# A hybrid decoder step: cached key pages turned by VectorE, one log-forget suffix for all batches, prompt attention laid between the pages

**Trace summary.** How to read it: one execution, slowest core, us unless ns; L and a number is a source line. 1 busy time by engine, 2 the same in 40 slices (tenths; PEclk the granted TensorE clock), 3 DMA queues, 4 the chain that set the end, 5 groups by cost and what they waited for, 6 DMA issues and landing times.

```text
span 3283.3 us, 63238 instructions
## 1 busy us (share of the span) xinstructions
PE 3108.0 (95%) x26547; PEld 2866.0 (87%) x26547; DVE 1454.4 (44%) x2121; ACT 1089.4 (33%) x1630; POOL 174.6 (5%) x274
## 2 busy tenths in 40 slices
PE   7998999999999999889999989899999999899998
PEld 7888999999966666689999884789999888899998
DVE  3546444333451211254442499664432454644422
ACT  3433222232275444442222341532222343322222
POOL 1001000014000000010000100010000100100001
PEclk9998999999989999899999999999999999999999
DMA  4133233323215999722333220222332213333331
GB/s 115 58 103 109 85 89 96 90 67 78 77 68 201 376 388 392 289 69 85 89 98 89 64 64 13 59 71 84 89 99 83 65 58 103 111 89 89 95 93 46
DMA packets 472464, 368.11 MB, mean 112 GB/s; under 512 B 24745, under 2 KB 436830, under 8 KB 472316
## 3 DMA queue, kind: packets, MB, share of 16 engines
q1 hardware_dynamic: 459248, 349.25, 33.1%
q10 hardware_dynamic: 11020, 16.22, 1.4%
q0 software_dynamic: 2048, 0.53, 0.2%
HBM read 348.68 MB, written 17.26 MB: 111 GB/s over the span
## 4 chain that ended last, share of the span: by engine, by line
PE 81%; DVE 11%; ACT 5%; issue 2%; POOL 2%; DMA 0%; SPq 0%; ACTq 0%; POOLq 0%; DVEq 0%
PE acc L832 62%; PE acc L1382 3%; DVE big L2287 3%; PE acc L1351 2%; PE acc L1423 2%; PE acc L864 2%; DVE h_lo L1680 1%; POOL xT L812 1%; ACT mix L2767 1%; DVE wsp L1632 1%; DVE yT L1648 1%; PE acc L943 1%; DVE big L1708 1%; PE acc L1366 1%; PE acc L1404 1%
## 5 line engine op out<-in xcount | busy, mean ns | idle before, releaser
L1632 DVE TENSOR_TENSOR wsp<-ring,wsp 128x1024 fp32r<-128x1024 f32 (+1 forms) x360 | 467.4, 1300 | 1098.9 <-ACT wsp L2394 1098.7
L832 PE MATMUL acc<-h_hi,wsp 128*128 128x272 f32 x5376 | 896.7, 289 | 3.2 <-ACT rstd L2451 3.2
L832 PE MATMUL acc<-h_lo,wsp 128*128 128x272 f32 x4320 | 897.3, 289 | 0.0
L2394 ACT ACTIVATE wsp<-ring 128x1024 fp32r<-128x1024 f32 (+1 forms) x360 | 401.8, 1117 | 1378.3 <-PE acc L832 1305.2
L832 PEld LDWEIGHTS acc<-h_hi,wsp 128*128 128x128 f32 x5376 | 758.0, 189 | 3.5 <-issue 3.5
L832 PEld LDWEIGHTS acc<-h_lo,wsp 128*128 128x128 f32 x4320 | 685.9, 190 | 0.0
L832 PE MATMUL acc<-i_hi,wsp 128*128 128x272 f32 x2560 | 439.6, 293 | 21.1 <-DVE wsp L1632 13.4
L832 PE MATMUL acc<-g_hi,wsp 128*128 128x272 f32 x2640 | 439.5, 288 | 0.0
L832 PEld LDWEIGHTS acc<-i_hi,wsp 128*128 128x128 f32 x2560 | 370.0, 193 | 24.5 <-issue 18.7
L832 PEld LDWEIGHTS acc<-g_hi,wsp 128*128 128x128 f32 x2640 | 371.7, 188 | 0.0
L832 PE MATMUL acc<-g_lo,wsp 128*128 128x272 f32 x1320 | 272.1, 288 | 0.0
(11 more groups left out here) (407 smaller groups left out, 3242.0 us busy)
## 6 DMA issues: line engine op xcount, KB each, us to landing
ring<-in_ffn_w SPq DMA_DIRECT2D x176, 512.0 KB, 3.9
mix<-in_cache_fox_v SPq DMA_DIRECT2D x96, 512.0 KB, 9.3
mix<-in_cache_fox_k SPq DMA_DIRECT2D x92, 512.0 KB, 8.6
ring<-in_ffn_w SPq DMA_DIRECT2D x64, 704.0 KB, 4.4
big<-in_cache_fox_k SPq DMA_DIRECT2D x32, 512.0 KB, 7.9
big<-in_cache_fox_v SPq DMA_DIRECT2D x32, 512.0 KB, 12.8
ring<-in_conv_w SPq DMA_DIRECT2D x24, 512.0 KB, 3.9
ring<-in_gla_wr SPq DMA_DIRECT2D x16, 512.0 KB, 3.6
```

The source lines that it names most:

```text
L832: last = pe.matmul(acc[:, bank + h, 0:HALF], wsp[:, s, w, k * P:(k + 1) * P], rhs[:, k0 + k, h * HALF:(h + 1) * HALF], start=start and k = ...
L1632: dve.tensor_tensor(wsp[:, s, 1, 0:tiles * P], ring[:, slot, 0:tiles * P], wsp[:, s, 0, 0:tiles * P], ALU.subtract).then_inc(wlo_done, 1)
L2394: act.activation(wsp[:, slot % SPLITS, 0, 0:tiles * P], ring[:, slot, 0:tiles * P], ACT.Copy)\
```

**Starting point.**

| | before |
|---|---|
| time, median of 3 runs (lowest to highest) | 3283.85 us (3281.36 to 3288.21) |
| span of the profiled execution | 3283.3 us |
| PE busy | 3108.0 us (95%) |
| DVE busy | 1454.4 us (44%) |
| ACT busy | 1089.4 us (33%) |
| POOL busy | 174.6 us (5%) |
| moved by DMA | 368.11 MB, mean 112 GB/s |

**Reference program.**

```python
def fox_prompt(x, wq, wk, wv, wf, bf, wo):
    ...
        logits = (jnp.einsum('bqhd,bkhd->bhqk', qb, k).astype(jnp.float32) * FOX_SCALE
                  + cb[..., :, None] - cum[:, :, None, :])
        logits = jnp.where(pb[:, None] >= k_pos[None, :], logits, NEG_INF)
        p = jax.nn.softmax(logits, axis=-1).astype(v.dtype)
        return jnp.einsum('bhqk,bkhd->bqhd', p, v)
...
def fox_sample(x, k_pool, v_pool, lf_pool, page_table, wq, wk, wv, wf, bf, wo):
    ...
    k_past = k_pool[page_table].reshape(b, -1, FOX_HEADS, FOX_DH)
    v_past = v_pool[page_table].reshape(b, -1, FOX_HEADS, FOX_DH)
    ...
    suffix = (lax.cumsum(lf_all, axis=1, reverse=True) - lf_all).transpose(0, 2, 1)
    logits = (jnp.einsum('bqhd,bkhd->bhqk', q.astype(k_all.dtype), k_all).astype(jnp.float32) * FOX_SCALE
              + suffix[:, :, None, :] - suffix[:, :, p_len:, None])
    ...
    o = jnp.einsum('bhqk,bkhd->bqhd', p, v_all).reshape(b, n, FOX_HEADS * FOX_DH).astype(x.dtype)
```

**Change tried.**

- Key pages are no longer transposed by TensorE. Each page is loaded by four DMAs of 32 partitions, with rows of 256 elements (1 KB), so that VectorE can transpose 32x32 blocks in place, two instructions for a pair of pages.
- TensorE takes the turned pair directly, with 256 columns to a matmul.
- The log-forget suffix of all 8 sequences is made once (32 matmuls into four banks, copied by ScalarE); each pair of pages adds its part with four matmuls against a selection matrix.
- ScalarE, not VectorE, copies the scores out of PSUM; VectorE takes their maximum per 512 columns.
- Pages use four slots of a pair each, and loads begin before the prompt attention. The 66 prompt steps stand between the pairs of pages: nine or so for each sequence. The prompt's values are transposed first.
- The prompt attention has two pairs of score banks in place of four, and one in place of three. The output weights are loaded when the last value page has been used.
- The sequence loops are unrolled on the compute engines.

```diff
+        PAIR_SLOTS = 4
+
+        def page(slot, s):
+
+            return part(M0 + (2 * slot + s) * D, D)
+
+        def page_pair(slot):
+
+            return part(M0 + 2 * slot * D, 2 * D).rearrange("p (n d k) -> p d n k", d=8, k=32)
...
+        suffix = yflat[:, LFN:LFN + KEYS]
...
+        qz = rflat[:, RS:RS + 512].rearrange("p (b d n) -> p b d n", b=2, d=8)
+        pick = rflat[:, RS + 512:RS + 512 + 2 * P].rearrange("p (b n) -> p b n", b=2)
+        z = rflat[:, 2 * RS:2 * RS + KEYS + NS]
+        ptb = (rstd[:, 0:512], rflat[:, 2 * RS + KEYS + NS:2 * RS + KEYS + NS + 512])
...
+                def keys_in(slot, numbers):
+
+                    for s, number in enumerate(numbers):
+                        for dq in range(4):
+                            sp.dma_start(page(slot, s)[32 * dq:32 * (dq + 1), :].rearrange("p (t c) -> p t c", t=4),
+                                         cache_k[0, ds(number, 1)].rearrange("a (t j) h d -> j (a t) (h d)", j=32)
+                                         [:, :, dq * 256:(dq + 1) * 256]).then_inc(page_in[2 * slot + s], 16)
+
+                def values_in(slot, numbers):
+
+                    for s, number in enumerate(numbers):
+                        sp.dma_start(page(slot, s), cache_v[0, ds(number, 1)].rearrange("a p h d -> p (a h d)"))\
+                          .then_inc(page_in[2 * slot + s], 16)
 
                 numbers = page_numbers(0)
-                eight(0, cache_k, numbers, 0, None, 0)
+                sp.wait_ge(nat_out, 16 * PT)
+                keys_in(0, numbers[0:2])
+                sp.wait_ge(v_turned, 1)
+                for g in range(1, K_HALF):
+                    if g >= PAIR_SLOTS:
+                        sp.wait_ge(pair_used, g - PAIR_SLOTS + 1)
+                    keys_in(g % PAIR_SLOTS, numbers[2 * g:2 * g + 2])
+                with sp.Fori(0, DB - 1) as b:
+                    numbers = page_numbers(b + 1)
+                    for g in range(4):
+                        sp.wait_ge(pair_used, b * UNITS + (K_HALF + g - PAIR_SLOTS + 1))
+                        keys_in(g % PAIR_SLOTS, numbers[2 * g:2 * g + 2])
+                    numbers = page_numbers(b)
+                    for v in range(8):
+                        sp.wait_ge(pair_used, b * UNITS + (K_HALF + 4 + v - PAIR_SLOTS + 1))
+                        values_in(v % PAIR_SLOTS, numbers[2 * v:2 * v + 2])
+                    numbers = page_numbers(b + 1)
+                    for g in range(4, K_HALF):
+                        sp.wait_ge(pair_used, b * UNITS + (K_HALF + 8 + g - PAIR_SLOTS + 1))
+                        keys_in(g % PAIR_SLOTS, numbers[2 * g:2 * g + 2])
+                numbers = page_numbers(DB - 1)
+                for v in range(8):
+                    sp.wait_ge(pair_used, value_pair(DB - 1, v) - PAIR_SLOTS + 1)
+                    values_in(v % PAIR_SLOTS, numbers[2 * v:2 * v + 2])
                 sp.wait_ge(pv_out, PAIRS)
-                sp.nop()
-                eight(1, cache_k, numbers, 1, None, 0)
-                eight(0, cache_k, page_numbers(1), 0, page_turned, 0)
-                after_k(0)
-                with sp.Fori(0, DB - 2) as b:
-                    eight(0, cache_k, page_numbers(b + 2), 0, v_used, b * NPAGES + 8)
-                    after_k(b + 1)
-                numbers = page_numbers(DB - 1)
-                eight(0, cache_v, numbers, 0, v_used, (DB - 2) * NPAGES + 8)
-                eight(1, cache_v, numbers, 1, page_turned, (DB - 1) * NPAGES + 8)
+                sp.wait_ge(pair_used, UNITS * DB)
                 load_out(w_view(fox_wo[0]))
 
...
+            def forget_suffix():
+
+                pe.wait_ge(later_done, 1)
+                for c in range(4):
+                    wait_banks((c,))
+                    for g in range(4 * c, 4 * c + 4):
+                        dst = acc[:, c, (g % 4) * PAGE:(g % 4 + 1) * PAGE]
+                        pe.matmul(dst, lf[:, g].rearrange("p b h -> p (b h)"), strict[:], start=True, stop=False,
+                                  skip_group_check=True)
+                        last = pe.matmul(dst, later[:, g].rearrange("p b h -> p (b h)"), ones[:], start=False, stop=True,
+                                         skip_group_check=True)
+                    last.then_inc(suffix_full, 1)
+                    t.out[c] += 1
+
...
+            def prompt_rows(i):
+
+                m, q = divmod(i, PT)
+                bank, n, at = 2 * (i % 2), (q + 1) * P, slice(q * P, (q + 1) * P)
+                if q == 0:
+                    pe.wait_ge(split_lo, 2 * m + 3)
+                if i >= 2:
+                    pe.wait_ge(rows_out, 2 * (i - 1))
+                for k, (a, b) in enumerate(((q_hi, k_hi), (q_lo, k_hi), (q_hi, k_lo))):
+                    for e in range(2):
...
+            def prompt_cols(i):
+
+                m, k = divmod(i, PT)
+                at = slice(k * P, (k + 1) * P)
+                if i:
+                    pe.wait_ge(cols_out, 2 * i)
+                else:
+                    pe.wait_ge(shift_lo, 1)
+                for n, (a, b) in enumerate(((k_hi, q_hi), (k_lo, q_hi), (k_hi, q_lo))):
...
+            def attention():
+
+                def sample_keys(b, g):
+
+                    chunk, pair = 4 * b + g // 2, key_pair(b, g)
+                    bank, cols = 4 + chunk % 2, slice((g % 2) * 256, (g % 2 + 1) * 256)
+                    if g == 0:
+                        pe.wait_ge(prepared, b + 1)
+                    if g % 2 == 0 and chunk >= 2:
+                        pe.wait_ge(scores_out, chunk - 1)
+                    pe.wait_ge(turned, K_HALF * b + g + 1)
+                    keys = page_pair(pair % PAIR_SLOTS)
                     for e in range(2):
-                        rows, h = slice(e * DH, (e + 1) * DH), 2 * m + e
-                        pe.matmul(acc[:, bank + e, k * P:SEQ], head_of[rows, h:h + 1].to_broadcast([DH, P]),
-                                  shift_r[rows, k * P:SEQ], start=False, stop=False, skip_group_check=True)
+                        for l in range(4):
+                            strip, d = slice(32 * l, 32 * (l + 1)), 2 * l + e
+                            last = pe.matmul(acc[strip, bank, cols], qz[:, b % 2, d, :], keys[:, d], start=(e == 0),
+                                             stop=False, skip_group_check=True, tile_position=(0, 32 * l))
+                    last.then_inc(pair_used, 1)
+                    for l in range(4):
+                        strip = slice(32 * l, 32 * (l + 1))
+                        last = pe.matmul(acc[strip, bank, cols], pick[:, b % 2, strip], suffix[:, g * 256:(g + 1) * 256],
+                                         start=False, stop=True, skip_group_check=True, tile_position=(0, 32 * l))
+                    if g % 2:
+                        last.then_inc(scores_full, 1)
+
...
+                def sample_values(b):
+
                     turn(b, 0)
-                    for u in range(1, 5):
-                        turn(b, u)
-                        weigh(b, u - 1, places, loads)
-                    weigh(b, 4, places, loads)
+                    turn(b, 1)
+                    weigh_new(b)
+                    for v in range(8):
+                        if v % 2 == 0 and v < 6:
...
+                for g in range(K_HALF):
+                    sample_keys(0, g)
+                    if g == 4:
+                        new_keys(0)
+                    prompt_step(step_after(0, g))
+                for b in range(DB - 1):
+                    for g in range(4):
+                        sample_keys(b + 1, g)
+                        prompt_step(step_after(b + 1, g))
+                    sample_values(b)
+                    for g in range(4, K_HALF):
+                        sample_keys(b + 1, g)
+                        if g == 4:
+                            output(b)
+                            new_keys(b + 1)
+                        if g < K_HALF - 1:
+                            prompt_step(step_after(b + 1, g))
+                sample_values(DB - 1)
                 output(DB - 1)
...
+            def turn_keys(b, g):
+
+                pair = key_pair(b, g)
+                slot = pair % PAIR_SLOTS
+                for s in range(2):
+                    dve.wait_ge(page_in[2 * slot + s], landed(pair))
+                    last = dve.transpose(page(slot, s), page(slot, s))
+                last.then_inc(turned, 1)
+
+            def attention():
+
+                def chunk_max(b, n):
+
+                    chunk = 4 * b + n
+                    dve.wait_ge(scores_full, chunk + 1)
...
+                for g in range(K_HALF):
+                    if g < K_HALF - 1:
+                        turn_keys(0, g + 1)
+                    else:
+                        turn_keys(1, 0)
+                    if g % 2:
+                        chunk_max(0, g // 2)
+                    if g == 4:
+                        new_scores(0)
+                    prompt_step(step_after(0, g))
```

(155 more changed lines are left out.)

561 lines of the change are left out of this document (215 added, 346 removed).

**Predicted.** DMA was to bound the merged stage: 367 us from about 912 us, ending near 1285, not 1361, 76 us less; output weights give back some 6 us. The sum was given as -70 us: 3212 us, between 3172 and 3275.

**Outcome.** The kernel now needs 1.6% more time.

The changed kernel takes 3336.36 us (median of 4 runs), the kernel before 3284.21 us: a ratio of 1.0158 (95% interval 1.0146 to 1.017), 52 us slower. The forecast was 72 us faster.

A forecast was written before the change was run, and what follows sets the result against it.

The forecast's parts named there:

- Loads can start some 110 us earlier: Prompt attention, 903 to 1024 us, moves almost nothing; prompt steps laid between the pages let loads start some 110 us earlier.
- TensorE has room for both: Prompt attention and page stages: without page transposes (133.5 us) and with smaller triangular products, TensorE's 428 us busy fall to 280.
- 128 turns by VectorE cost about 150 us: Merged stage: VectorE takes over 128 turns of 1024 columns, about 150 us, and stays below 300 us busy.
- Key pages in 1 KB pieces come at 343 GB/s: Key loads: 343 GB/s, estimated between value pages' 393 and weights' 291 GB/s, so 67 MB take 196 us.
- The queues bound the merged stage with little slack: Prompt attention and pages merged: DMA bounds them, 367 us from about 912 us, ending near 1280, say 1285, not 1361.
- Late output weights give back some 6 us: Output weights, loaded only after the last page, give back some 6 us.
- The strongest way to the other side: Loads into 32 partitions, or VectorE's in-place turns, at half the assumed pace: about 3300 us; slower given 0.12.

**Why the prediction was wrong.**

The main cause is the new key loads. With one plain 512 KB load per key page in place of four loads of 32 partitions each, and nothing else changed, the kernel took 3265.3 us instead of 3336.4: the loads cost 71 us, more than the 52 us by which the change is slower than the 3284.2 us of before.

The steps of the prediction, one by one:

- Loads can start some 110 us earlier once the prompt steps lie between the pages: right. The DMA share is 1.01 from 903 to 962 us, where it was 0.02. That almost nothing moved before 1024 us was read too strongly: from 962 us on the share was 0.27, as eight of the 256 pages were loaded there.
- TensorE has room for both: right in kind, too small in size. It was put at 280 us of work and is busy 366 of 526 us. Part of that is the clock, granted at 0.81 on the mean of the stage where it was 0.97: sixteen score matmuls take 1.07 us where it is 0.96 and 1.97 us where it is 0.50, the lower of its two levels.
- 128 turns by VectorE cost about 150 us: right, 157.1 us.
- Key pages in 1 KB pieces come at 343 GB/s, put between the rates of two packet sizes, so that all keys take 196 us: this is the step that failed. It took the packet's size as the only thing that counts. The size by itself was priced well: 1 KB packets that reach all 128 partitions took 46 ns, which on 16 engines is 356 GB/s. But the keys came at 232 GB/s, at which 67 MB take 289 us, 93 us more than forecast, and the runs show two limits there. A load that reaches only 32 or 64 partitions stretches its packets whatever their size: from 46 to 78 ns at 1 KB and from 159 to 269 or 281 ns at 4 KB, 232 to 244 GB/s with the queues full. And SyncE issues one DMA per 0.50 to 0.52 us, which at 128 KB each is at most 262 or 252 GB/s; with four loads of all 128 partitions to a page, packets were back at 46 ns, the queues idle for 27% of the time, and the kernel at 3293.7 us. Each limit by itself holds the keys to 232 to 262 GB/s, so easing one gave only 32 us (the four loads of 32 partitions in the order 0, 2, 1, 3, 3304.1 us) or 43 us (four loads of all partitions).
- The queues bound the merged stage with little slack, some 5 us: wrong as well. With plain loads the stage took 445 us where 134.2 MB at 380 GB/s need 353, a slack of 92 us. VectorE's total was right, but its work stands in bunches: among pairs of key pages it was busy 20.11 of 21 us, among pairs of value pages 2.67 of 18. With the turns cut to 32 of 1024 columns and plain loads the kernel took 3216.1 us, 49 us less; with key and value pairs alternating and plain loads, 3244.1 us, 21 us less. So VectorE's turns are part of the slack; how much is the bunches and how much the handoffs between engines, and what the other 48 us of the stage are, stays open.
- Late output weights give back some 6 us: nearly right. From the last value matmul to the projection it was 5 us (1375.0 to 1380.1 us) and is now 9 us (1419.8 to 1429.0 us).

The strongest way to the other side was named and priced, loads into 32 partitions at half the assumed pace and about 3300 us, and a slower kernel was given 12%. Its mechanism came true, though not its sizes: the loads ran at 232 of the 343 GB/s, two thirds, and the time was 3336 us. Nothing in the trace of before spoke for or against it, since no page load there was cut so, and that was a reason for a wide range and not for a small chance.

So from 3212 to 3336 us: 71 us are the loads against plain ones; the rest is slack, 53 us above the forecast with plain loads, although plain keys, at the values' 393 GB/s, would be 25 us faster than the forecast had them (67 MB in 171 us instead of 196). What also stays open is why another order of the four loads eases their packets (78 to 66 ns) and a second queue, with GpSimd loading partitions 64 to 127, does not (75 ns, 3329.3 us). Of the kernels that compute all of the reference, the best with the change was 3304.1 us; none beat the 3284 us of before.

**What to carry to other kernels.**

Moving a transpose to another engine can hand its cost to the loads: if the new layout needs loads of some partitions only, price each load by partitions reached, by engines used and by the time that issuing takes, and not by bytes per packet alone. Read a DMA share of 1.0 together with GB/s: 1.0 at 232 GB/s is a different limit from 1.0 at 390. And check the busy share of the engine that takes over work in the stretch where it takes it over; a mean of 60% hid a stretch of 96%.

**What the runs showed of the hardware.**

- Loads into 32 and into 64 partitions ran at 244 and 237 GB/s with 4 KB packets of 269 and 281 ns, against 380 GB/s and 159 ns for loads of all 128.
- SyncE's key loads, with an address from a register, left every 0.50 to 0.52 us (0.32 to 0.33 us of it the instruction itself; 0.65 us for loads of 64 partitions): 128 KB each are then at most 252 to 262 GB/s from this engine, 512 KB each no limit.
- A load whose slowest step on one side counts 4 kept 27.2% of the 16 DMA engines in work, with four or five packets under way for 97% of the time; it moved 97 GB/s, and the kernel took 3732.9 us.
- In-place 32x32 turns of a 128x1024 float32 page took 1.24 us, two of them back to back 2.35 us.
- With the same 32-partition loads alternating with value loads, instead of eight pairs of one and then eight of the other, the value packets went from a mean of 175 to 211 ns and the time from 3304.1 to 3352.2 us; the engines' order changed with it, so the cause of the time is not shown.
